# Finer waits for the recurrence's loads, and small products placed inside the next unit's accumulation

### What is the reference?

```python
u = rmsnorm(x, norm_mix) @ w_in            # pool, q, forget fwd, forget bwd, value, gate
f = lb + (1 - lb) * sigmoid(u_f);  k = 1 - f;  log_f = log(f)
# per head (4 heads of 128), forwards and, on reversed tokens, backwards:
S_t = diag(f_t) S_{t-1} + k_t v_t^T
o_t = S_t^T silu(q_t)
o   = o_fwd + o_bwd
o   = o * rsqrt(mean(o * o) + EPS) * gain * silu(u_g)
x   = x + [pooled ; o] @ w_out
# then x + experts(rmsnorm(x)), and a last rmsnorm
```

### Which lines change?

SyncE no longer waits, ahead of a head's loads, for all fifteen stored units of that head. Each load waits for the stored unit that it reads. The value of a backward step gets a semaphore of its own, and stands after the two other loads; in the last head the first two loads stand ahead of the waits and loads for the output projection. On TensorE, scores and key-value products of a step become two functions. After the scores come k steps 0 and 1 of the next unit, then the key-value products, k steps 2 and 3, the mean square of the forward group before (where there is one), and the rest. The arithmetic is the same.

```diff
-            per_head = 16 * sum(3 if STEPS[m][0] == BWD else 2 for m in range(n % 2, NS, 2))
-            return h * per_head + 16 * sum(3 if STEPS[m][0] == BWD else 2 for m in range(n % 2, n + 1, 2))
+            return h * (2 * 16 * NS // 2) + 2 * 16 * (n // 2 + 1)
...
             def recurrence_loads(h):
-                if static(h, HEADS - 1):
-                    sp.wait_ge(gemm_done, unit_number(HEADS - 1, UNITS))
-                    for j in range(NG):
-                        sp.wait_ge(mix_stored[j], 16 * PK)
-                    load_part(0)
-                    load_part(1)
-                for s in range(3):
-                    sp.wait_ge(u_stored[s], h * (16 * SECTIONS) + 16 * SECTIONS)
                 for n, (d, g) in enumerate(STEPS):
...
                     ge(sp, kT_ready, h * NS + (n - 1))
-                    for j, sec in enumerate((Q, FF + d, VAL)[:3 if d == BWD else 2]):
+                    for j, sec in enumerate((Q, FF + d)):
+                        sp.wait_ge(u_stored[g], h * (16 * SECTIONS) + 16 * (sec + 1))
                         sp.dma_start(rin[:, n % 2, j, :],
...
+                    if static(h, HEADS - 1) and n == 0:
+                        sp.wait_ge(gemm_done, unit_number(HEADS - 1, UNITS))
+                        for j in range(NG):
+                            sp.wait_ge(mix_stored[j], 16 * PK)
+                        load_part(0)
+                        load_part(1)
                     if d == BWD:
+                        sp.wait_ge(u_stored[g], h * (16 * SECTIONS) + 16 * (VAL + 1))
+                        sp.dma_start(rin[:, n % 2, 2, :],
+                                     u_dram[ds((h * SECTIONS + VAL) * P, P), g * GT:(g + 1) * GT]
+                                     ).then_inc(v_loaded[n], 16)
                         gg = NG - 1 - g
+                        sp.wait_ge(u_stored[gg], h * (16 * SECTIONS) + 16 * (OG + 1))
...
-                    pe.wait_ge(rin_loaded[n % 2], in_slot(h, n))
+                    pe.wait_ge(v_loaded[n], h * 16 + 16)
...
                     to_tokens(h, n)
-                    scores_and_updates(h, n)
+                    scores(h, n)
+                    if more:
+                        bank_for_unit(h + 1, u)
+                        unit_part(u, 0, 2)
+                    else:
+                        bank_for_part(v)
+                        part_of_tile(v, 0, 2)
+                    updates(h, n)
+                    if more:
+                        unit_part(u, 2, 4)
+                    else:
+                        part_of_tile(v, 2, 4)
                     if d == FWD and g > 0:
                         mean_square(h, g - 1)
                     if more:
-                        unit(h + 1, u)
+                        unit_part(u, 4, KT)
                         unit(h + 1, u + 1)
                     else:
-                        first_part(2 * n + 1)
+                        part_of_tile(v, 4, PK)
+                        bank_for_part(v + 1)
+                        part_of_tile(v + 1)
                         if n + 1 < NS:
                             first_part(2 * n + 2)
                     block_outputs(h, n)
```

More of the change, by code:

```diff
@@ L275, in trunk_program @@
         rin_loaded = [sem(f"rin_loaded{s}") for s in range(2)]
+        v_loaded = [sem(f"v_loaded{s}") for s in range(NG)]
         ogate_loaded = [sem(f"ogate_loaded{s}") for s in range(NG)]
@@ L1436, in _, with product @@
             pe.wait_ge(consts_ready, FIRST_CONSTS)
-            def product(u, slot, g):
-                for k in range(KT):
+            def product(u, slot, g, k0=0, k1=KT):
+                for k in range(k0, k1):
                     last = pe.matmul(PROJ[u % 3][:, :], wsec[:, slot, k, :], nT[:, k, g * GT:(g + 1) * GT],
                                      start=(k == 0), stop=(k == KT - 1))
-                last.then_inc(gemm_done, 1)
+                if k1 == KT:
+                    last.then_inc(gemm_done, 1)
             def pool_unit(g, c):
@@ L1460, in mean_squares, with bank_for_unit @@
                 pe.matmul(XSUM[:, :], ones[:, :], square_sum[:, :], start=True, stop=True).then_inc(meansq_ready, 1)
-            def unit(h, u):
+            def bank_for_unit(h, u):
                 sec, g = divmod(u, NG)
@@ L1473, in unit, with unit_part @@
                     wait_left_bank(pe, h - 1, UNITS - 3 + u)
-                product(u, sec, g)
+            def unit_part(u, k0, k1):
+                product(u, u // NG, u % NG, k0, k1)
+            def unit(h, u):
+                bank_for_unit(h, u)
+                unit_part(u, 0, KT)
             def pool_map(c):
@@ L1513, in to_tokens, with scores @@
                 last.then_inc(kT_ready, 1)
-            def scores_and_updates(h, n):
+            def scores(h, n):
                 d, g = STEPS[n]
@@ L1528, in scores_and_updates, with updates @@
                 last.then_inc(sc_ready, 1)
+            def updates(h, n):
+                g = STEPS[n][1]
+                r = h * NS + n
                 pe.wait_ge(ktok_ready, r + 1)
@@ L1558, in mean_square, with bank_for_part, part_of_tile @@
                 pe.matmul(MS[:, :], ones[:, :], osq[:, :], start=True, stop=True).then_inc(ms_ready, 1)
-            def first_part(t):
[L1562 to L1575, removed]
+            def bank_for_part(v):
+                t = v // 2
+                if v == 0:
+                    pe.wait_ge(wout_loaded, 16)
+                if v % 2 == 0:
+                    pe.wait_ge(mixp_loaded[t % 2], 16 * (t // 2) + 16)
+                if v < 3:
+                    wait_left_bank(pe, HEADS - 1, UNITS - 3 + v)
+                else:
+                    pe.wait_ge(part_ready, v - 2)
+            def part_of_tile(v, k0=0, k1=PK):
+                t, half = divmod(v, 2)
+                for k in range(k0, k1):
+                    last = pe.matmul(PROJ[v % 3][:, :], mixp[:, t % 2, k, :],
+                                     wfirst[:, k, half * HALF:(half + 1) * HALF],
+                                     start=(k == 0), stop=(k == PK - 1))
+                if k1 == PK:
+                    last.then_inc(part_done, 1)
+            def first_part(t):
+                for v in (2 * t, 2 * t + 1):
+                    bank_for_part(v)
+                    part_of_tile(v)
             def recurrence(h):
@@ L1584, in recurrence @@
                     u = BEFORE + PER_STEP * n
+                    v = 2 * (2 * n + 1)
                     to_tokens(h, n)
-                    scores_and_updates(h, n)
+                    scores(h, n)
[3 more added lines that the diff above has]
+                    else:
+                        bank_for_part(v)
+                        part_of_tile(v, 0, 2)
+                    updates(h, n)
+                    if more:
+                        unit_part(u, 2, 4)
+                    else:
+                        part_of_tile(v, 2, 4)
                     if d == FWD and g > 0:
```

### What does the profiler show before the change?

The page is one execution under the profiler, slowest core; times in us unless marked ns, Lnnn a source line. Parts: engine busy times, 40 slices in busy tenths (PEclk is TensorE's granted clock), DMA queues, the critical chain, the costliest instruction groups (busy, mean ns, idle before and its releaser), DMA issues.

```text
span 1707.1 us, 20384 instructions
## 1 busy us (share of the span) xinstructions
PE 1592.7 (93%) x7532; PEld 795.0 (47%) x7532; DVE 537.5 (31%) x1115; ACT 396.1 (23%) x578; POOL 167.6 (10%) x230
## 2 busy tenths in 40 slices
PE   7999999999999988998948999999999999999990
PEld 3444455546545545554524444444444444444440
DVE  4840064345536426353572111111111111111114
ACT  4020154354355343123411000000000000000004
POOL 2010000000000000100011111111011111111100
PEclk9999999999999998999967999999999999999995
DMA  5132132142132333335938788888889988898848
GB/s 216 50 113 74 66 130 80 45 142 88 50 104 77 112 136 127 135 119 198 336 125 356 263 336 336 332 332 334 336 339 344 343 332 333 332 332 334 332 157 307
DMA packets 76851, 368.43 MB, mean 216 GB/s; under 512 B 9072, under 2 KB 21872, under 8 KB 63600
## 3 DMA queue, kind: packets, MB, share of 16 engines
q1 hardware_dynamic: 57488, 300.90, 46.0%
q0 software_dynamic: 18720, 65.02, 12.4%
q10 hardware_dynamic: 576, 1.59, 0.2%
HBM read 301.42 MB, written 66.06 MB: 215 GB/s over the span
## 4 chain that ended last, share of the span: by engine, by line
PE 91%; DVE 3%; DMA 2%; issue 2%; ACT 2%; DVEq 0%; ACTq 0%; SPq 0%; POOLq 0%
PE bank L1703 28%; PE bank L1441 24%; PE bank L1727 14%; PE bank L1572 7%; PE bank L1453 5%; PE bank L1614 2%; PE bank L1696 2%; PE bank L1531 2%; PE bank L1548 1%; PE bank L1547 1%; PE bank L1526 1%; PE bank L1718 1%; PE bank L1632 1%; PE bank L1626 1%; PE bank L1483 1%
## 5 line engine op out<-in xcount | busy, mean ns | idle before, releaser
L1703 PE MATMUL bank<-wup,xgT 128*128 128x512 f32 x1088 | 480.1, 594 | 1.4 <-ACT xgT L935 1.4
L1441 PE MATMUL bank<-wide,mid 128*128 128x512 f32 x960 | 417.4, 594 | 2.6 <-issue 2.6
L1703 PEld LDWEIGHTS bank<-wup,xgT 128*128 128x128 f32 x1088 | 204.5, 191 | 246.2 <-issue 244.1
L1441 PEld LDWEIGHTS bank<-wide,mid 128*128 128x128 f32 x960 | 182.0, 191 | 227.7 <-issue 227.5
L1727 PE MATMUL bank<-wide,hidT 128*128 128x512 f32 x544 | 240.9, 596 | 4.2 <-DVE hidT L1411 4.2
L1727 PEld LDWEIGHTS bank<-wide,hidT 128*128 128x128 f32 x544 | 101.3, 191 | 119.3 <-issue 119.3
L1572 PE MATMUL bank<-early,mid 128*128 128x512 f32 x288 | 124.8, 592 | 0.0
L942 ACT ACTIVATE sil<-bank 128x512 f32<-128x512 f32 x34 | 20.3, 597 | 434.5 <-PE bank L1703 434.5
L1384 DVE TENSOR_SCALAR mid<-bank,gate_of 128x512 f32<-128x512 f32 x68 | 51.0, 751 | 212.3 <-PE bank L1727 212.3
L731 POOL DMA_INDIRECT x_dram<-mid,sidx x34 | 53.6, 1577 | 644.0 <-DVE mid L1384 297.3
L935 ACT ACTIVATE xgT<-bank 128x512 f32<-128x512 f32 x70 | 38.1, 594 | 275.1 <-PE bank L1696 275.1
(11 more groups left out here) (214 smaller groups left out, 1327.3 us busy)
## 6 DMA issues: line engine op xcount, KB each, us to landing
wup<-w SPq DMA_DIRECT2D x68, 2048.0 KB, 17.9
wide<-w SPq DMA_DIRECT2D x34, 2048.0 KB, 9.5
u_dram<-ustage POOLq DMA_DIRECT2D x60, 256.0 KB, 2.4
rin<-u_dram SPq DMA_DIRECT2D x60, 256.0 KB, 4.3
mid<-w_in SPq DMA_DIRECT2D x23, 512.0 KB, 3.4
wide<-x_t SPq DMA_DIRECT2D x12, 512.0 KB, 11.3
mix_dram<-mixst POOLq DMA_DIRECT2D x24, 256.0 KB, 2.6
mid<-x_all SPq DMA_DIRECT2D x12, 512.0 KB, 5.5
```

Source lines behind the costliest of these rows:

```text
L1441: last = pe.matmul(PROJ[u % 3][:, :], wsec[:, slot, k, :], nT[:, k, g * GT:(g + 1) * GT], start=(k == 0), stop=(k == KT - 1))
L1703: last = pe.matmul(bank[out_bank][:, :], xgT[:, k, :], weights[:, s, k, :], start=(k == 0), stop=(k == KT - 1))
```

### How fast was the old version?

| what | value |
| --- | --- |
| median of three runs (lowest to highest) | 1710.05 us (1709.49 to 1710.27) |
| profiled execution, its time / its span | 1708.72 us / 1707.1 us |
| TensorE busy in the span | 1592.7 us, 93% |
| VectorE / ScalarE busy in the span | 31% / 23% |
| 231 to 622 us, recurrences of heads 0 to 2: TensorE busy of 391 us | 379.7 us |
| 622 to 652 us, start of the last head: TensorE busy, granted clock | 19.8 us, 0.83 |
| 652 to 794 us, rest of the last head: TensorE busy of 142 us | 139.3 us |
| 794 to 1707 us, output projection, routing, experts | 913 us |

### What did the forecast say?

The prediction took TensorE to set the pace, so only its waits count: 7.7 + 3.96 = 11.7 us off the kernel before gives 1698.4 us, with a range of 1694.5 to 1703 us.

### Faster or slower?

The edit saved 0.57% of the run time.

The changed kernel takes 1700.32 us (median of five runs, 1699.40 to 1701.02) against 1709.73 us of the kernel before: the ratio is 0.9943, with a 95% interval of 0.9932 to 0.9954, so 7.9 to 11.6 us are gone. The two traces differ by 8.9 us: spans of 1707.1 and 1698.2 us.

The account below looks back on a forecast made before the run.

Parts of the forecast that it names:

- The products' wait: TensorE's key-value products waiting for ScalarE's copy of the keys, 8 times: all 7.7 us were to go.
- The keys' wait: TensorE's first transposes in the last head, waiting 8.8 us for the keys: 3.96 us to go, about 4.8 us to stay.
- The last head's first value load: Values in the last head: still stored late, but to land near 636 us, ahead of the keys.
- The mean squares' wait: Four TensorE waits, put at each head's last mean square, 6.0 us in all: none of it was to go.
- The split: One more change between large and small matmuls per step on TensorE: charged nothing.
- The loss of 0.6 us a step: Interrupted accumulations expose weight loads and drain in 24 steps: 14.4 us lost against 11.7, ending at 1712.8 us; slower, chance 0.03.
- The lower clock behind the last head's wait: TensorE's lower clock after the idle stretch at the last head's start: left as it is, no gain counted.
- what follows starts sooner by as much: Everything after the two waits on TensorE's path was to start sooner by the full 11.7 us.

### Why was the prediction right, and which term was mis-sized?

**The main cause.** The gain of 9.4 us (1709.73 to 1700.32 us) comes from two waits of TensorE. The key-value products no longer wait for ScalarE's copy of the keys, and the last head's keys come earlier. With TensorE's new order alone the kernel lost 6.7 us and the products' wait fell from 7.7 us to nothing; with the new loads alone it lost 2.4 us and the wait for the keys fell from 8.8 to 4.7 us. The sum of the two, 9.1 us, is the whole within the intervals.

**The products' wait, forecast at 7.7 us: right.** Two k steps are enough cover for waits of at most 1.0 us. With the new loads, and the new order in the backward steps alone, where nothing had waited, all 7.7 us stood again and the time was 1707.29 us, beside 1708.49 us with the new loads alone, so it is the wait that counts and not the closer packing of products.

**The keys' wait, forecast to shorten by 3.96 us and not to vanish: right.** It fell from 8.76 to 4.81 us. The prediction held that the previous head's normalisation sets the rest. A kernel that computes the next head's first logarithm and exponents ahead of that normalisation has no wait there at all, and takes 1692.46 us. The last head's first value load was to land ahead of the keys, and did: 2.9 us after its issue at 626.67 us, where the keys came at 636.7 us. Part of what stood in the chain is a table load of ScalarE, 1.28 us in the trace. The Trainium skill, in "ScalarE: Activation LUTs", section "What ACT_TABLE_LOAD costs", measures about 1283 ns for it; the trace agrees.

**The mean squares' wait, forecast to stay: right.** The 6.0 us in four waits are 6.0 us in four waits still.

**The split, charged with nothing: it even gained a little.** Interrupting an accumulation cost nothing; a backward step became 0.07 us shorter, and a head with two waits of 0.97 us lost 2.29 us and not 1.94. The loss of 0.6 us a step, named as the strongest way to a slower kernel, did not appear.

**The lower clock behind the last head's wait, left as it was: right.** Over the 10 us behind the wait the granted clock was 0.74 before and 0.75 after; shortening the idle time from 8.8 to 4.8 us did not save it, and taking it away did (1.00). Behind a wait of 4.7 us it was 0.83 with the new loads alone, and behind one of 4.8 us 0.70 with the new order in the backward steps alone, so it varies, and not by the length of the wait. The four value transposes there took 1.12 us, and 0.60 us where the clock was full. The Trainium skill, in "TensorE: Matmul & The Clock Gate", section "What's actually happening", has two levels of the clock, 1.2 and 2.4 GHz. The rows agree with two levels: whole windows at 1.00, one at 0.50 (876 to 910 us of the kernel before, where TensorE was busy for 15.46 of 34 us), and means between where a window spans both.

**The step that was mis-sized: "what follows starts sooner by as much".** By the traces the recurrence gained 9.10 us in its heads and 3.95 at the last head's start, 13.05 in all, more than the 11.7 forecast. But other stretches gave 4.15 us back, so the trace is 8.9 us shorter:

- At the start of the kernel, 0.71 us. The first 16 products took 9.60 us and not 8.86: the first six follow one another at 0.75 to 0.98 us, where before it was the first four at 0.85 to 0.99 us; the rest follow at 0.43 us. The kernels of this study differ there from one to the next (8.85 to 9.60 us), so this is not shown to belong to the change.
- At the second pass of the heads' loop, 1.41 us. TensorE's pause there is 3.5 us and not 2.6, and the 48 records behind it took 22.94 us and not 22.43. The records do not follow the pause: with the new order alone they took 23.19 us behind a pause of 2.8 us.
- In the output projection, 1.18 us, and in the ranking and the experts 0.85 us, of which 0.50 us are the experts' first 16 products, 9.36 us at a granted clock of 0.76 against 8.86 us at 0.80. The projection took 82.1 us before and 82.5 to 84.4 us in the five others (the changed kernel and four variants of it), with 2.7 to 3.4 us of waits for its loads where there were 2.5. What makes it so is open.

The pause is the part of this that the change brings. These are the loads on SyncE's queue around it, first in the kernel before:

```profile
479.99 0.33 SPq L450 DMA_DIRECT2D mid<-w_in  x1
487.09 2.09 SPq L496 DMA_DIRECT2D rin<-u_dram  x3
```

and in the kernel after:

```profile
476.12 0.33 SPq L450 DMA_DIRECT2D mid<-w_in  x1
476.74 0.85 SPq L489 DMA_DIRECT2D rin<-u_dram  x2
```

The recurrence's loads used to go out after the pause, and now go out right behind the weights, 3.7 us ahead of it. Windows of those 3.7 us and of the pause, before and then after (stretch and its us; busy us of TensorE, its weight loads, VectorE, ScalarE and GpSimd; granted clock, DMA share, GB/s):

```profile
480.60:484.30 3.70, 2.26 (x13) 1.25 (x11) 0.69 (x1) 1.77 (x3) 0.03 (x1) 1.00 0.70 215
484.30:487.00 2.70, 0.08 (x2) 0.07 (x1) 0.00 (x0) 2.66 (x4) 0.51 (x1) 0.95 0.28 103
```

```profile
476.70:480.40 3.70, 2.26 (x13) 1.28 (x11) 0.69 (x1) 1.75 (x3) 0.01 (x1) 1.00 0.87 269
480.40:484.00 3.60, 0.08 (x2) 0.05 (x1) 0.27 (x1) 3.25 (x4) 0.53 (x1) 0.63 0.44 165
```

The DMA engines are busier ahead of the pause (0.87 against 0.70) and in it (0.44 against 0.28). In all six traces the pause goes with the loads: 2.6 and 2.8 us in the two kernels with the old ones, 3.5 to 3.6 us in the four with the new ones, whatever TensorE's order. That the new loads lengthen it is shown.

The wait has no releaser in the profile, but the DMA packets say more. In the kernel before, one packet of 16 KB of an instruction queue is all that starts in the first 1.0 us of the pause (DMA queues, 484.31 to 485.31 us: packets, MB, share):

```profile
DMA packets 1, 0.02 MB, mean 16 GB/s; under 512 B 0, under 2 KB 0, under 8 KB 0
...
q8 instruction: 1, 0.02, 5.9%
```

In the kernel after, the queue of the loads fills the DMA engines first (480.5 to 481.2 us):

```profile
q1 hardware_dynamic: 145, 0.26, 96.7%
```

The instruction packet starts there at 481.31 us, 0.87 us into the pause. In all six traces TensorE goes on 1.7 us after this packet has landed. The packet starts with the pause in the two kernels with the old loads, and 0.8 to 0.9 us into it in the four with the new ones, which is the difference. So the pause most likely is TensorE waiting for its own instructions, fetched behind the loads; that this queue is TensorE's is inferred from these times.

### What carries over to other kernels?

A wait of one microsecond on the engine that sets the pace is worth filling with independent work that is already there, even from the middle of an accumulation: the interruption cost nothing here, and nearly all of the gain came in the steps that had waited. Where a wait is to be cut by an earlier load, look at what else its consumer's engine does first: here half of the wait belonged to the order on ScalarE and VectorE, and moving that order gave back the clock too. Loads that are let go earlier land in another stretch, and what they meet there is part of the price.

### What was not expected of the hardware?

TensorE pauses once, at the second pass of the heads' loop, for 2.6 to 3.6 us. It goes on 1.7 us after a 16 KB packet of an instruction queue has landed, and loads in flight put that packet off by 0.8 to 0.9 us. An idle stretch cut from 8.8 to 4.8 us left the lower clock behind it about as it was (0.74 and 0.75 over 10 us, and 0.70 and 0.83 in two variants with 4.8 and 4.7 us of idle time), while removing the stretch removed it. The records behind an idle time vary from kernel to kernel by half a microsecond or more (the first 16 products of the kernel took 8.85 to 9.60 us, the first 16 of the experts 8.83 to 9.36), and this is not shown to come from the change.
